# A hybrid decoder layer on eight cores: part of a head group's projections, the rope tables and the cache copies at other places in the order

**Profiler page.** The page is one execution under the profiler, slowest core; times in us unless marked ns, Lnnn a source line. Parts: engine busy times, 40 slices in busy tenths (PEclk is TensorE's granted clock), DMA queues, the critical chain, the costliest instruction groups (busy, mean ns, idle before and its releaser), DMA issues.

```text
span 1356.3 us, 22345 instructions; the slowest of 8 cores (1334.1 to 1356.3 us)
## 1 busy us (share of the span) xinstructions
PE 1130.9 (83%) x7192; PEld 569.9 (42%) x7192; DVE 716.7 (53%) x1257; ACT 448.1 (33%) x908; POOL 265.4 (20%) x236
## 2 busy tenths in 40 slices
PE   2767999987777886999998879999999999990293
PEld 1355546454243442444453434444444444440141
DVE  1511674754555663544449875372644537460297
ACT  0122434443333332333335673304132240420142
POOL 3433331410224233000003341000000000020044
PEclk9888999987788987999999999999999999995697
DMA  9987124898986849877698516699999999999622
GB/s 184 167 163 169 47 81 114 162 177 176 161 155 131 154 85 165 159 135 130 117 188 221 183 54 124 102 166 165 167 165 165 165 164 165 164 164 164 163 93 109
DMA packets 57699, 199.48 MB, mean 147 GB/s; under 512 B 6162, under 2 KB 18578, under 8 KB 51316
## 3 DMA queue, kind: packets, MB, share of 16 engines
q1 hardware_dynamic: 40820, 127.24, 41.9%
q0 software_dynamic: 16768, 70.82, 34.4%
HBM read 249.12 MB, written 106.89 MB: 262 GB/s over the span
## 4 chain that ended last, share of the span: by engine, by line
PE 61%; DMA 13%; SPq 7%; DVE 7%; issue 4%; ACT 4%; POOL 3%; DVEq 0%; ACTq 0%; POOLq 0%
PE ps L593 18%; PE ps L871 15%; PE ps L857 13%; SPq L1598 7%; PE ps L627 3%; PE ps L837 3%; DMA y<-arena 2%; DMA arena<-xmt 2%; PE ps L744 2%; PE ps L651 2%; DMA k2048p<-arena 2%; DMA arena<-wao 1%; DMA osc<-arena 1%; DMA arena<-kv 1%; ACT arena L959 1%
## 5 line engine op out<-in xcount | busy, mean ns | idle before, releaser
L593 PE MATMUL ps<-arena 128*128 128x512 bf16 (+2 forms) x1760 | 354.0, 357 | 52.8 <-DMA arena<-xmt 33.8
L871 PE MATMUL ps<-arena 128*128 128x512 bf16 x1088 | 242.6, 383 | 64.7 <-ACT arena L1087 59.8
L593 PEld LDWEIGHTS ps<-arena 128*128 128x128 bf16 x1760 | 156.1, 101 | 238.4 <-issue 104.6
L857 PE MATMUL ps<-arena 128*128 128x512 bf16 (+1 forms) x1280 | 242.8, 349 | 1.2 <-ACT arena L1077 0.9
L871 PEld LDWEIGHTS ps<-arena 128*128 128x128 bf16 x1088 | 106.7, 99 | 194.1 <-issue 71.0
L1398 DVE TENSOR_TENSOR arena<-ps,arena 128x512 f32<-128x512 f32 x238 | 161.0, 690 | 37.2 <-DVE arena L1398 29.3
L1386 DVE TENSOR_TENSOR arena<-arena 128x512 bf16<-128x512 f32 (+1 forms) x80 | 52.1, 652 | 218.0 <-ACT arena L1087 218.0
L857 PEld LDWEIGHTS ps<-arena 128*128 128x128 bf16 x1280 | 115.3, 98 | 123.7 <-issue 5.0
L1087 ACT ACTIVATE arena<-ps 128x512 f32<-128x512 f32 (+1 forms) x160 | 82.3, 530 | 250.9 <-PE ps L857 250.5
L959 ACT ACTIVATE arena<-ps,arena 128x256 bf16<-128x256 f32 x192 | 75.5, 477 | 119.8 <-DVE arena L1202 86.5
L1301 DVE TENSOR_TENSOR arena<-ps,arena 128x512 f32<-128x512 f32 x64 | 41.3, 687 | 101.5 <-PE ps L744 86.5
(11 more groups left out here) (134 smaller groups left out, 1082.7 us busy)
## 6 DMA issues: line engine op xcount, KB each, us to landing
kv2048s<-c SPq DMA_DIRECT2D x64, 1020.0 KB, 49.8
arena<-kv POOLq DMA_DIRECT2D x24, 1024.0 KB, 13.6
kv512s<-c SPq DMA_DIRECT2D x16, 1008.0 KB, 16.9
arena<-xm SPq DMA_DIRECT2D x17, 512.0 KB, 6.1
y<-arena SPq DMA_DIRECT2D x17, 512.0 KB, 2.6
arena<-wup POOLq DMA_DIRECT2D x8, 1024.0 KB, 19.6
arena<-wdn POOLq DMA_DIRECT2D x8, 1024.0 KB, 19.9
osc<-arena SPq DMA_DIRECT2D x16, 264.0 KB, 6.2
```

Source lines behind the costliest of these rows:

```text
L593: m = pe.matmul(ps[B.bank(key)][:, 0:n], w[:, kc, :], xsrc[:, kc, tok], start=(kc == 0), stop=(kc == KC - 1))
L857: m = pe.matmul(ps[B.bank(x)][:, 0:n], wup_t[G % 2][:, kc, fi * 128:(fi + 1) * 128], x1B[bi][:, kc, :], start=(kc == 0), stop=(kc == KC - 1))
L871: m = pe.matmul(ps[B.bank(key)][:, :], hid[G % 2][bi][:, fi, tt % 4 * 128:tt % 4 * 128 + 128], wdn_t[G % 2][:, fi, hf * 512:(hf + 1) * 512 ...
```

**Starting point.**

| what | value |
|---|---|
| time, median of 3 runs | 1354.3 us (1351.24 to 1356.81) |
| the profiled execution | 1357.36 us, span of its slowest core 1356.3 us |
| spans of the eight cores | 1334.1 to 1356.3 us |
| granted TensorE clock, mean | 0.921 to 0.926 of full speed |
| PE busy | 1130.9 us (83%) |
| DVE busy | 716.7 us (53%) |
| ACT busy | 448.1 us (33%) |
| POOL busy | 265.4 us (20%) |
| DMA moved | 199.48 MB, mean 147 GB/s |

**Task.**

```python
def decoder_layer(x, pos, conv_prev, kv_prev, w_in, b_gate, conv_w, w_conv_out, w_attn_out, w_o, ...):
    z = jnp.einsum('btd,dn->btn', x, w_in)
    gb, gc, hc = z[..., 0:D_CONV], z[..., D_CONV:2 * D_CONV], z[..., 2 * D_CONV:3 * D_CONV]
    yc, conv_state = short_conv(gb, gc, hc, conv_prev, conv_w)      # gb * causal conv3(gc * hc)
    for gi, (window, dil) in enumerate(((128, 1), (512, 4), (2048, 16))):
        q, k = rope(z[...q of gi]), rope(z[...k of gi]);  v = z[...v of gi]
        ...                          # attention over distances d, 2d, ... <= window, 4 heads of 64
        kv_new.append(kv)            # prompt: the last rows of k, v
                                     # samples: the old cache moved by 8 rows, with 8 new rows behind it
    ya = ...                         # the groups merged by softmax of their log sums
    gates = jax.nn.sigmoid(z[..., -2 * D_MODEL:] + b_gate)
    mixed = gates[..., :D_MODEL] * (yc @ w_conv_out) + gates[..., D_MODEL:] * (ya @ w_attn_out)
    x1 = layer_norm(ALPHA * x + mixed @ w_o)
    x2 = layer_norm(ALPHA * x1 + square(relu(x1 @ w_up)) @ w_down)
    return x2, conv_state, kv_new
```

**Change tried.**

- The K projections of group 1's five token blocks and the first eight of its 17 V pieces are put among and behind the `kp` and `vp` steps of group 2, ahead of the attention; only its Q and its other V pieces stay among the units of group 2. For that, the memory is laid out anew: the buffers of group 1 no longer share space with `xpr` (one of its two now lies in the space of the attention's P and PT), and waits that guarded the sharing go.
- The rope tables of the core's own tokens, two loads of the whole before, are five loads, one for each token block: the first at the start, each other one after a wait for the x block before it. The first table of the prompt's context is loaded behind them.
- The places at which copies are issued: two more in the phase before the attention, three for each of the units 0 to 6 and one for each of 7 to 15, two more among the units 16 to 23, every token tile of the output stage from the fourth on instead of every other one, and 3 of 7 `u` steps instead of 4 of 7 in the FFN's groups 1 to 5.
- The `ct` step of a conv channel block follows the first `c` step of the next one; the zeroing and filling of `Qbd` follow the first and second `c` step.

```diff
@@ -150,8 +150,7 @@
     caches = [din("c128", [NSEQ, 128, 512]), din("c512", [NSEQ, 512, 512]), din("c2048", [NSEQ, 2048, 512])]
-    cosm = din("cosm", [128, T])
-    sinm = din("sinm", [128, T])
+    tabm_d = din("tabm", [128, 2 * T])
     tabp_d = din("tabp", [5, 128, 1024])
@@ -177,7 +176,7 @@
         for name in ("mm xpl2 rope rpo vpe kc ve st ex ptd oe mg mga mgp yte one ya cinit "
-                     "d_const d_ident d_mask d_xp0 d_xp1 d_xq d_xm0 d_xm1 d_xm2 d_xm3 d_xm4 d_tp0 d_tp1 d_tabm "
+                     "d_const d_ident d_mask d_xp0 d_xp1 d_xq d_xm0 d_xm1 d_xm2 d_xm3 d_xm4 d_tp0 d_tp1 d_tb0 d_tb1 d_tb2 d_tb3 d_tb4 "
                      "d_w0 d_w1 d_w2 d_w3 d_w4 d_ok0 d_ok1 d_vst0 d_vst1 d_vst2 d_cpy d_os0 d_os1 d_os2 d_rb0 d_rb1 "
@@ -206,8 +205,9 @@
         OS = [Sf[:, 528 * i:528 * i + 528].rearrange("p (j c) -> p j c", j=2) for i in range(3)]
-        Pb = ar.alloc(BF16, 2, 4, 256)
-        PTt = ar.alloc(BF16, 2, 8, 128)
+        PPt = ar.alloc(BF16, 4096)
+        Pb = PPt[:, 0:2048].rearrange("p (j h k) -> p j h k", j=2, h=4)
+        PTt = PPt[:, 2048:4096].rearrange("p (j a k) -> p j a k", j=2, a=8)
@@ -218,20 +218,16 @@
         alloc_group(1)
-        tabm = ar.alloc(F32, 2, T)
+        tabm = ar.alloc(F32, 2 * T)
         wr = [ar.alloc(BF16, 2048) for _ in range(5)]
...
         vst = [ar.alloc(F32, 256) for _ in range(3)]
-        ar.free(kT[1], qT[1], Vx[1])
-        xpr = [ar.alloc(BF16, KC, 512) for _ in range(2)]
-        tpr = [ar.alloc(F32, 2, 512)]
-        ar.free(*xpr, *tpr)
-        kT[1] = ar.alloc(BF16, 2, 512 + TP)
-        qT[1] = ar.alloc(BF16, 2, TP)
-        Vx[1] = ar.alloc(BF16, 20, 4, 66)
         xq = ar.alloc(BF16, KC, 512)
-        tpr.append(ar.alloc(F32, 2, 512))
+        tpr = [None, ar.alloc(F32, 2, 512)]
+        tpr[0] = ar.alloc(F32, 2, 512)
+        xpr = [ar.alloc(BF16, KC, 512), PPt.rearrange("p (k n) -> p k n", k=KC)]
+        ar.free(xpr[0], tpr[0])
         ar.free(kT[2], qT[2], Vx[2])
@@ -258,7 +254,7 @@
         wg_t = [ar.alloc(BF16, 2, KC, 128)]
-        ar.free(kT[0], qT[0], Vx[0], Pb, PTt)
+        ar.free(kT[0], qT[0], Vx[0], PPt)
         Wc = ar.alloc(BF16, 4, D)
@@ -314,11 +310,17 @@
             L += [("qk", 2, bi, 0), ("qk", 2, bi, 1)]
-        L += [("v", 2, idx) for idx in range(5)]
+        early = [("qk", 1, bi, 1) for bi in range(NB)] + [("v", 1, idx) for idx in range(8)]
+        L += [("v", 2, idx) for idx in range(3)]
         for b in range(4):
...
             for r in range(4):
-                L += [("vp", 2, 4 * b + r)] + ([("v", 2, 5 + 3 * b + r)] if r < 3 else [])
+                idx = 3 + 4 * b + r
+                L += [("vp", 2, 4 * b + r)] + ([("v", 2, idx)] if idx < 17 else [])
+                if r % 2:
+                    L.append(early.pop(0))
+            if b == 3:
+                L += early
         for g in (1, 0):
@@ -326,10 +328,11 @@
                 fill += [("vp", 1, r) for r in range(4)]
-            fill += [("qk", g, bi, 1) for bi in range(NB)] + [("qk", g, bi, 0) for bi in range(NB)]
-            if g == 0:
-                fill += [("vp", 0, 0)]
-            fill += [("v", g, idx) for idx in range(17)]
+            if g == 1:
+                fill += [("qk", g, bi, 0) for bi in range(NB)] + [("v", g, idx) for idx in range(8, 17)]
+            else:
+                fill += [("qk", g, bi, 1) for bi in range(NB)] + [("qk", g, bi, 0) for bi in range(NB)]
+                fill += [("vp", 0, 0)] + [("v", g, idx) for idx in range(17)]
             L += spread(groups, fill, lambda x: COST[x[0]])
@@ -339,10 +342,10 @@
             groups += [[("PT", u - 1), ("S", u), ("RB", v)], [], [("PV", u - 1)] + ([("MG", v - 1)] if v >= 1 else []), [("YT", v - 2)] if v >= 2 else []]
-        groups += [[("PT", 23)], [("PV", 23), ("MG", 7), ("YT", 6)], [], []]
+        groups += [[("PT", 23)], [("PV", 23), ("MG", 7), ("YT", 6)], [], [], []]
         fill = []
         for i in range(4):
-            fill += ([("ct", i - 1)] if i > 0 else []) + [("c0", i)] + [("c", i, bi) for bi in range(NB)]
+            fill += [("c0", i), ("c", i, 0)] + ([("ct", i - 1)] if i > 0 else []) + [("c", i, bi) for bi in range(1, NB)]
         P4AT = len(L)
@@ -900,10 +903,11 @@
                         projections_over(act)
-                        act_qbd()
                     act_c0(x[1])
...
                     act_c(*x[1:])
+                    if x[1:] == (0, 1):
+                        act_qbd()
                 elif x[0] == "ct":
@@ -917,8 +921,6 @@
                 act.wait_ge(S["mm"], B.end(("PV", 7, 1)))
-            elif g == 1 and r == 0:
-                act.wait_ge(S["mm"], B.end(("vp", 2, 15)))
             act.wait_ge(S["mm"], B.end(("vp", g, r)))
@@ -1101,15 +1103,11 @@
             dve.memset(epsb, LN_EPS).then_inc(S["cinit"], 1)
-            dve.memset(Vx[2][:, :, :, 64:66], 1.0).then_inc(S["cinit"], 1)
+            for g in (2, 1):
+                dve.memset(Vx[g][:, :, :, 64:66], 1.0).then_inc(S["cinit"], 1)
             for x in L:
...
                     dve_rope(x)
-                elif x[0] == "vp":
-                    if x[1:] == (2, 15):
-                        dve.wait_ge(S["mm"], B.end(("vp", 2, 15)))
-                        dve.wait_ge(S["rope"], 4 * ROPE["kp", 2, 3] + 4)
-                        dve.memset(Vx[1][:, :, :, 64:66], 1.0).then_inc(S["cinit"], 1)
                 elif x[0] == "one":
@@ -1122,10 +1120,11 @@
                         projections_over(dve)
-                        dve.memset(Qbd, 0.0).then_inc(S["qb0"], 1)
                     dve_c0(x[1])
...
                     dve_c(*x[1:])
+                    if x[1:] == (0, 0):
+                        dve.memset(Qbd, 0.0).then_inc(S["qb0"], 1)
                 elif x[0] == "g":
@@ -1156,8 +1155,8 @@
                 t0, n = BLOCKS[x[2]]
-                cs, sn = tabm[:, 0, t0:t0 + n], tabm[:, 1, t0:t0 + n]
-                dve.wait_ge(S["d_tabm"], 32)
+                cs, sn = tabm[:, 2 * t0:2 * t0 + n], tabm[:, 2 * t0 + n:2 * t0 + 2 * n]
+                dve.wait_ge(S["d_tb%d" % x[2]], 16)
             else:
@@ -1242,7 +1241,6 @@
             if i > 0:
-                dve.wait_ge(S["mm"], B.end(("cT", i - 1)))
                 dve.wait_ge(S["c0"], NB * i)
@@ -1264,6 +1262,8 @@
             else:
+                if i > 0 and bi == 1:
+                    dve.wait_ge(S["mm"], B.end(("cT", i - 1)))
                 m = dve.tensor_tensor(ux[bi % 2][:, 2:2 + n], ps[B.bank(kC)][:, 0:n], hsb[hk % 2][:, 0:n], ALU.mult)
@@ -1450,8 +1450,8 @@
                     pool_w(7)
-                elif x == ("v", 1, 0):
-                    pool.wait_ge(S["mm"], B.end(("qk", 1, 4, 1, 1)))
+                elif x == ("vp", 1, 3):
+                    pool.wait_ge(S["mm"], B.end(("kp", 1, 0, 1)))
                     pool_w(8)
@@ -1565,8 +1565,6 @@
                     pool.wait_ge(S["mm"], B.end(("S", 7, 1, 3)))
-                elif g == 1:
-                    pool.wait_ge(S["mm"], B.end(("vp", 2, 15)))
             else:
@@ -1600,12 +1598,15 @@
             sp.dma_start(out=cw, in_=cwt).then_inc(S["d_const"], 16)
-            sp.dma_start(out=tabm[:, 0, :], in_=cosm).then_inc(S["d_tabm"], 16)
-            sp.dma_start(out=tabm[:, 1, :], in_=sinm).then_inc(S["d_tabm"], 16)
-            sp_tab(0)
+            sp_tb(0)
             nput = [0, 0]
...
             for at, x in enumerate(L):
+                if x[0] == "qk" and x[1] == 2 and x[3] == 0 and x[2] < 4:
+                    sp.wait_ge(S["d_xm%d" % x[2]], 16)
+                    sp_tb(x[2] + 1)
+                    if x[2] == 3:
+                        sp_tab(0)
                 if x[0] == "qk" and x[3] == 1:
@@ -1648,8 +1649,10 @@
                     sp.dma_start(out=convs_o, in_=cst[32:64, :]).then_inc(S["d_csts"], 16)
-                if x[0] == "S" and 1 <= x[1] < 16 or x[0] == "PT" and (x[1] < 16 and x[1] % 4 or x[1] >= 16 and x[1] % 2):
+                if x[0] == "S" and 1 <= x[1] < 16 or x[0] == "PT" and (x[1] < 7 or x[1] >= 16 and x[1] % 2) or x[0] == "PV" and (x[1] < 7 or x[1] in (18, 22)):
                     copy_at(B.end(x + ((1, 3) if x[0] == "S" else (1,))))
+                if x in (("vp", 2, 13), ("vp", 2, 15)):
+                    copy_at(B.end(x))
             sp.wait_ge(S["yae"], 16)
@@ -1661,7 +1664,7 @@
                 sp_xf(k)
-                if k % 2 == 0:
+                if True:
                     copy_at(B.end(("wo", k - 3, 0)))
@@ -1669,7 +1672,7 @@
                 if x[0] == "u" and x[1] > 0:
-                    if x[1] < 6 and UPN[x] * 4 % 7 < 4:
+                    if x[1] < 6 and UPN[x] * 3 % 7 < 3:
                         copy_at(B.end(x) - 1)
@@ -1686,6 +1689,10 @@
                 sp.wait_ge(S["d_yst%d" % s], 16 * len(range(s, NT, 4)))
+
+        def sp_tb(bi):
+            t0, n = BLOCKS[bi]
+            sp.dma_start(out=tabm[:, 2 * t0:2 * (t0 + n)], in_=tabm_d[:, 2 * t0:2 * (t0 + n)]).then_inc(S["d_tb%d" % bi], 16)
@@ -1814,7 +1821,8 @@
```

(3 more changed lines are left out.)

**Effect.** The edit saved 2.3% of the run time.

The changed kernel takes 1323.76 us (median; 1321.38 to 1324.91) against 1355.55 us (1351.24 to 1357.91) for the kernel before: ratio 0.9767, 95% interval 0.9737 to 0.9797, that is 31.8 us less. The forecast was 1284 us with a range from 1262 to 1310 us, so the kernel became faster, but by less than half of what was forecast.

The account below looks back on a forecast made before the run. The prediction took a DMA backlog of cache copies ahead of the y stores to set the kernel's end. Its terms: 1354 - 55 + 3 - 6 - 10 - 2 = 1284 us, 8 in 10 between 1262 and 1310 us.

Parts of the forecast that it names:

- The end: FFN and y stores: thirteen fewer copies take 82 us from the DMA backlog; of PE's 58.9 us wait, 55 us go.
- The output stage: From 700 to 830 us: seven added copies need 44 us of 55 us free DMA time; 3 us charged for late xf loads.
- Earlier copies in the attention: Attention: earlier copies use DMA time 46% free and ease the stretch behind; 2 us gained together with the reordered conv steps.
- Tables and projections: Phase one: fewer table loads share PE's xmt wait, 6 us; K projections and V pieces moved there fill idle PE, 10 us.
- Conv steps: Reordered conv steps, counted together with the earlier copies: 2 us gained.
- Slower, about 1375 us: Attention and output stage: copies delay osc, table, xf transfers by 7 us in ten places, backlog keeps 58.9 us; slower 0.03.

**Why the prediction was wrong.**

The kernel became 31.8 us faster (1355.6 to 1323.8 us, ratio 0.9767) where 70 us were forecast. **The main cause: the 13 copies of 1 MB that the change takes from the FFN are not free where it puts them. They fill the DMA engines in the attention and in the output stage, and make the small transfers that the engines wait for late. With those 13 copies left out, the others at their old places in these two stages, and the rest of the change as it is, the kernel took 1286.9 us (ratio 0.9417 to the 1365.1 us of the kernel before beside it).** It reached the output stage at 693.9 us and not at 708.1 us, and passed it in 117.6 us and not in 138.0 us: 14.2 and 20.4 us. A part of the new cache then stays unwritten, so that run gives the price of the copies and is no kernel to use. Point by point:

- *The end: nearly the whole wait of 58.9 us goes, 55 us gained.* Right. The last stretch of `d` matmuls went from 168.0 to 109.6 us, 58.4 us less, and its longest wait from 58.9 to 2.9 us; the y stores, which came at 1220 us and later, landed in 2.6 us. That the last copy was issued at 1160 us (median of the cores), as forecast, is in part luck: the forecast took 82 us off and had the FFN start earlier than before. It started 23.4 us later, and the last copy came 314 us after its first `d` matmul instead of 409 us, 95 us less.
- *The output stage: 55 us of DMA time are free, seven more copies need 44 us and fit; 3 us charged.* This step failed. It cost 20.6 us (117.4 to 138.0 us from the first `wo` to the first `d`). Two things were misread. The free time was taken over 700 to 830 us, but the copies are issued while PE works through the token tiles, and these were done by 795 us. The kernel before, in tens of us (length; busy us of PE, PEld, DVE, ACT, POOL; PEclk; DMA share; GB/s):

```profile
700.00:710.00 10.00, 10.00 (x74) 5.63 (x73) 4.36 (x9) 3.50 (x6) 0.00 (x0) 1.00 0.99 200
710.00:720.00 10.00, 10.00 (x48) 4.54 (x47) 8.83 (x17) 3.04 (x4) 0.00 (x0) 1.00 0.63 208
720.00:730.00 10.00, 7.50 (x42) 3.50 (x41) 9.58 (x18) 4.10 (x6) 3.13 (x2) 1.00 0.95 263
730.00:740.00 10.00, 7.70 (x44) 3.48 (x42) 9.45 (x16) 6.17 (x8) 4.29 (x3) 1.00 0.95 204
740.00:750.00 10.00, 8.07 (x48) 3.81 (x48) 9.45 (x17) 6.35 (x8) 4.34 (x2) 1.00 0.81 204
750.00:760.00 10.00, 9.33 (x55) 4.74 (x56) 7.90 (x14) 5.12 (x8) 4.70 (x2) 1.00 0.64 163
760.00:770.00 10.00, 9.36 (x56) 4.55 (x55) 7.83 (x13) 8.20 (x11) 4.57 (x2) 1.00 0.55 211
770.00:780.00 10.00, 8.60 (x46) 3.93 (x45) 9.45 (x17) 6.63 (x9) 2.49 (x2) 1.00 0.54 190
780.00:790.00 10.00, 9.36 (x56) 4.62 (x55) 7.90 (x15) 6.29 (x9) 4.70 (x2) 1.00 0.29 115
790.00:800.00 10.00, 9.33 (x50) 4.27 (x47) 7.83 (x14) 6.18 (x8) 2.35 (x1) 1.00 0.16 64
800.00:810.00 10.00, 4.83 (x32) 2.33 (x32) 7.63 (x13) 7.45 (x11) 4.83 (x3) 1.00 0.01 2
```

  The ten shares from 700 to 800 us add up to 65.1 us of work, which leaves 34.9 us, less than the 44 needed; the rest of the "free" 55 us lay behind the last tile. And the xf loads stand in one queue with the copies, with three buffers. In the changed kernel they landed after 20.9 us instead of about 6, so each round of three tiles waited for one of them. The chain of the changed kernel (start us, us, what):

```profile
727.83 16.64 DMA arena<-xm
...
745.99 22.43 DMA arena<-xm
769.94 22.08 DMA arena<-xm
793.55 22.84 DMA arena<-xm
```

  The two shares were told apart on the chip. With the xf loads issued by ACT into a queue of their own and all 14 copies kept, they landed in 13.6 us, the stage took 124.8 us and the kernel 1310.7 us: 13.2 of the 20.6 us were order in the queue, 7.4 us remained with the engines 96% busy, near the 9 us by which the seven copies did not fit. The Trainium skill, DMA: Bandwidth & Descriptors, Queues, rings and completion order, says that each DMA engine takes turns between the queues that have work for it; the 13.6 us against 20.9 us agree with that.
- *Earlier copies in the attention use DMA time that is 46% free; no cost charged.* This step failed too, by the same reading of an average. The 16 small copies go first; with three copies per unit instead of about two, the 1 MB copies began at 195.5 us instead of 247.2 us, and seven of them were issued before 230 us, where before there were none (medians of the cores). At 6.3 us each that is 44 us of DMA time in 35 us, in front of the stores of V. How long those took to land, in the kernel before and then in the changed one (us, least, median, most):

```profile
DMA to landing us min/median/max: 1.9/2.9/3.9
```

```profile
DMA to landing us min/median/max: 15.2/28.0/30.6
```

  With three `vst` buffers, from which V is stored, ACT stood still, and PE behind it: 32.8 us from attention unit 8 to unit 9, 9.0 before. With only the places of the copies changed, and the projections as before, the same step took 35.9 us; with the 13 copies left out, 9.6 us. A queue of its own for V did not help: 18.1 us to landing, the wait passed on to the stores of the attention's results, and the kernel took 1332.0 us. The Trainium skill, DMA: Bandwidth & Descriptors, Rules for kernel authors, says that spreading transfers over issuing engines adds no bandwidth; that run agrees: from 205 to 255 us its DMA engines moved 177 GB/s, and 174 GB/s in the changed kernel.
- *Tables and projections: 6 and 10 us.* Right in sign, too large in size. The first matmul came 6.5 us earlier (24.7 to 18.2 us), unit 0 came 11.8 us later, as it has more work ahead of it, and unit 8 came 7.4 us earlier, or 10.3 us with the 13 copies left out, when 16 were forecast. After the lost time of the attention the kernel was 2.8 us late at the output stage; with the 13 copies left out it was 11.4 us early there. The copies' places alone gave 22.1 us, so the rest of the change gives about 10 us, where with the conv steps 18 were forecast.
- *Conv steps: 2 us.* Not settled. PE's wait at the `ct` step fell from 13.4 to 2.9 us, and with the old order put back it was 13.6 us; the stretch from unit 16 to the first `w_conv_out` matmul took 208.4 us, and 211.1 us with the old order. But the total moved by no more than the runs can tell (1327.7 us, ratio 0.9721 against 0.9767, intervals that overlap).
- *Slower, about 1375 us, if copies delay osc, table and xf transfers in ten places and a backlog still meets the y stores.* Its first half is what happened, in two places rather than ten: V, not the tables, and xf; the `osc` stores held DVE for 8.4 us. Its second half did not, as the end was free of the backlog.

Between the output stage and the FFN, moving copies was a plain exchange: with the output stage's seven copies put back into the FFN, the stage gave back 20.2 us, the end lost 19.6 us, and the kernel took 1324.36 us, unchanged.

**What to carry to other kernels.**

Before background copies are moved into "free" DMA time, read that time in slices of about ten microseconds and only over the part in which the copies are in fact issued; then compare the rate, here 6.3 us of DMA for each copy against the time between two issues. Look in the same queue for the small transfers with few buffers behind which an engine waits (here xf and V): with the copies ahead of them these landed after 20.9 and 28.0 us instead of 6.1 and 2.9 us. A run that leaves the moved work out shows how much of a missing gain it has taken.

**What the runs showed of the hardware.**

The xf loads, moved into another queue than the bulk copies, landed sooner (13.6 against 20.9 us), though the DMA engines were as busy (a share of 0.96 in both) and moved as much (206 and 207 GB/s). In the attention the same was tried with the stores of V: they landed after 18.1 instead of 28.0 us, but a store that stayed in the old queue took 34.56 us, and the kernel became slower (1332.0 against 1323.8 us). The order of the queues chose who waits; the rate of the transfers did not grow.
